# Two heads of a delta-rule recurrence: block-diagonal 128-column squares, or compact 64-column ones with one product per head

### Which function is being tuned?

```python
def step(S, inp):
    r_t, w_t, k_t, v_t, kk_t, a_t = inp
    sa = jnp.einsum('bdhvk,bdhk->bdhv', S, -kk_t)
    S = S * w_t[..., None, :] + sa[..., :, None] * (kk_t * a_t)[..., None, :] + v_t[..., :, None] * k_t[..., None, :]
    y = jnp.einsum('bdhvk,bdhk->bdhv', S, r_t)
    return S, y
```

### What was edited?

The squares keep 64 columns: head one on partitions 0 to 63, head two on partitions 64 to 127. Each product becomes two, one in the upper left quarter of the array and one in the lower right. The transposes become products of that kind with a unit matrix. The products whose results hold two parts (128 + 64 columns) get 64 + 64 and go in groups of four chunks instead of two. The operands are written in one VectorE operation rather than one for each half. ScalarE no longer spreads v, nothing is zeroed, and x stays where it is.

```diff
+    def per_head(eng, o, lhs_t, rhs, start=True, stop=True):
+
+        for p0, p1 in heads:
+            mm = eng.matmul(o[p0:p1], lhs_t[p0:p1], rhs[p0:p1], start=start, stop=stop)
+        return mm
...
-    plan = [(0, "b_ar", *g) for g in PAIRS] + [(0, "k_ar", *g) for g in PAIRS]
+    plan = [(0, "b_ar", *g) for g in GROUPS] + [(0, "k_ar", *g) for g in GROUPS]
...
-                    width = P + CH if what in BY_DVE else P
+                    width = P if what in BY_DVE else CH
...
-                            mm = eng.matmul(o, B.b_bd[e_][:, c, :], B.ar[e_][:, c, :], start=True, stop=True)
+                            mm = per_head(eng, o, B.b[e_][:, c, :], B.ar[e_][:, c, :])
...
-                            mm = eng.transpose(o, TOKENS[what][0][e_][:, c, :], m.ident[:, :])
+                            mm = per_head(eng, o, TOKENS[what][0][e_][:, c, :], m.unit[:, :])
...
-                        mm = eng.matmul(m.bank(g)[:, P * j:P * j + P], B.abt[:, c0 + j, :], B.dd[:, c0 + j, :],
-                                        start=True, stop=True)
+                        mm = per_head(eng, m.bank(g)[:, CH * j:CH * j + CH], B.abt[:, c0 + j, :], B.dd[:, c0 + j, :])
...
-                            mm = eng.transpose(m.bank(3 + g)[:, P * j:P * j + P], B.dt[0][:, c0 + j, :], m.ident[:, :])
+                            mm = per_head(eng, m.bank(3 + g)[:, CH * j:CH * j + CH], B.dt[0][:, c0 + j, :], m.unit[:, :])
...
-                eng.matmul(m.bank(n % 6)[:, 0:P], B.b_tok[e_][:, x, :], B.cc[e_][:, x, :], start=True, stop=False)
-                eng.matmul(m.bank(n % 6)[:, 0:P], B.k_tok[e_][:, x, :], B.v_tok[:, x, :], start=False, stop=False)
+                o = m.bank(n % 6)[:, 0:CH]
+                per_head(eng, o, B.b_tok[e_][:, x, :], B.cc[e_][:, x, :], start=True, stop=False)
+                per_head(eng, o, B.k_tok[e_][:, x, :], B.v_tok[:, x, :], start=False, stop=False)
...
-            for p0, p1 in heads:
-                eng.activation(B.v_bd[p0:p1, :, p0:p1], chunks(v)[p0:p1], ACT.Copy).then_inc(vbd_ready, 1)
...
-                for p0, p1 in heads:
-                    ch(eng.tensor_tensor(B.k_bd[e_][p0:p1, :, p0:p1], chunks(B.kd[e_])[p0:p1], chunks(B.x3[e_])[p0:p1],
-                                         ALU.mult))
+                ch(eng.tensor_tensor(B.k_[e_], chunks(B.kd[e_]), chunks(B.x3[e_]), ALU.mult))
...
-            eng.dma_start(m.parked, m.x[:, :, :]).then_inc(parked, 16)
...
-            zero_mixing_buffers(eng, Chain(eng, pool), B)
```

More of the change, by code:

```diff
@@ L108, in __init__ @@
         self.block = sb("block", [P, 7, P])
-        self.level = sb("level", [P, 6, P])
-        self.tri = sb("tri", [P, 2, P])
+        self.level = sb("level", [P, 6, CH])
+        self.tri = sb("tri", [P, 2, CH])
+        self.unit = sb("unit", [P, CH])
         self.trid = sb("trid", [P, 2, CH])
@@ L243, in stage_prologue @@
     rows = [m.take(512) for i in range(2)]
+    triangle, wide = m.take(2, P), m.take(P)
     ada, loads = ada_view(m), param_loads(d, 0)
@@ L268, in _ @@
             for i in range(2):
-                ch(eng.tensor_copy(m.tri[:, i, :], m.block[:, 6, :]))
-            ch(eng.affine_select(out=m.tri[:, 0, :], in_=m.tri[:, 0, :], compare_op=ALU.is_ge, fill=0.0,
+                ch(eng.tensor_copy(triangle[:, i, :], m.block[:, 6, :]))
+            ch(eng.affine_select(out=triangle[:, 0, :], in_=triangle[:, 0, :], compare_op=ALU.is_ge, fill=0.0,
                                  base=-1, pattern=[[1, P]], channel_multiplier=-1))
-            ch(eng.affine_select(out=m.tri[:, 1, :], in_=m.tri[:, 1, :], compare_op=ALU.is_ge, fill=0.0,
+            ch(eng.affine_select(out=triangle[:, 1, :], in_=triangle[:, 1, :], compare_op=ALU.is_ge, fill=0.0,
                                  base=-1, pattern=[[-1, P]], channel_multiplier=1))
@@ L340, in _ @@
             for i in range(6):
-                ch(eng.tensor_tensor(m.level[:, i, :], m.block[:, i + 1, :], m.block[:, i, :], ALU.subtract))
+                ch(eng.tensor_tensor(wide, m.block[:, i + 1, :], m.block[:, i, :], ALU.subtract))
+                ch(eng.tensor_tensor(m.level[:, i, :], wide[:, 0:CH], wide[:, CH:P], ALU.add))
+            ch(eng.tensor_tensor(m.unit[:, :], m.ident[:, 0:CH], m.ident[:, CH:P], ALU.add))
             for i in range(2):
-                ch(eng.tensor_tensor(m.trid[:, i, :], m.tri[:, i, 0:CH], m.tri[:, i, CH:P], ALU.add))
-                ch(eng.tensor_tensor(m.trid[:, i, :], m.trid[:, i, :], m.ident[:, 0:CH], ALU.add))
-                ch(eng.tensor_tensor(m.trid[:, i, :], m.trid[:, i, :], m.ident[:, CH:P], ALU.add))
+                ch(eng.tensor_tensor(m.tri[:, i, :], triangle[:, i, 0:CH], triangle[:, i, CH:P], ALU.add))
+                ch(eng.tensor_tensor(m.trid[:, i, :], m.tri[:, i, :], m.unit[:, :], ALU.add))
             eng.wait_ge(sections, 4)
@@ L461, in mixing_buffers @@
     m.used = 0
-    b.a_tok, b.k_tok = ([m.take(NCH, P) for _ in range(2)] for _ in range(2))
     b.par, b.wc, b.by_tok = m.take(19), m.take(2, NCH), m.take(TILES, 2)
-    padding = m.take(2 * T + 6)
-    b.pad, b.tmp = padding[:, 0:T + 4], padding[:, T + 4:]
+    b.pad, b.tmp = m.take(T + 4), m.take(T + 2)
     b.v, b.nkk, b.ws = m.take(T), m.take(T), m.take(3, P)
[L467 to L475, removed]
+    b.s_in, b.s_fin = m.take(2, CH), m.take(2, CH)
+    b.ar, b.b_rb = ([m.take(NCH, P) for _ in range(2)] for _ in range(2))
+    b.b, b.k_ = ([m.take(NCH, CH) for _ in range(2)] for _ in range(2))
+    b.a_tok, b.k_tok, b.akt, b.rkt, b.dt = ([m.take(NCH, CH) for _ in range(2)] for _ in range(5))
+    b.v_tok, b.abt, first = (m.take(NCH, CH) for _ in range(3))
+    b.other = [first, b.dt[1]]
+    b.a, b.rt = [t[:, :, 0:CH] for t in b.ar], [t[:, :, CH:] for t in b.ar]
+    b.b_tok, b.rbt = [t[:, :, 0:CH] for t in b.b_rb], [t[:, :, CH:] for t in b.b_rb]
     free_w = m.w[:, 3:5].rearrange("p s k c -> p (s k c)")
@@ L479, in mixing_buffers @@
     b.k = m.ya[:, KB - 1, :]
[L480 to L486, removed]
+    b.q, b.e, b.sig, b.x3 = ([m.take(T) for _ in range(2)] for _ in range(4))
+    b.rate = [b.gate, b.ys]
     b.kd = [b.kds, b.v]
-    b.abt = parked[:, 4 * T:6 * T].rearrange("p (c t) -> p c t", t=P)
-    b.dd, b.xx, b.gg = b.b_bd[0], b.k_bd[0], [b.b_bd[1], b.k_bd[1]]
+    b.dd, b.xx, b.gg = b.b[0], b.k_[0], [b.b[1], b.k_[1]]
     b.yy, b.cc, b.states = b.a_tok, b.akt, b.dt
@@ L492, in mixing_buffers @@
     return b
[L495 to L499, removed]
 def stage_lowrank(m, l):
@@ L586, in stage_rwkv @@
     heads = ((0, CH), (CH, P))
-    TOKENS = {"a_tok": (B.a_bd, B.a_tok), "b_tok": (B.b_bd, B.b_tok), "k_tok": (B.k_bd, B.k_tok)}
-    plan = [(0, "b_ar", *g) for g in PAIRS] + [(0, "k_ar", *g) for g in PAIRS]
+    TOKENS = {"a_tok": (B.a, B.a_tok), "b_tok": (B.b, B.b_tok), "k_tok": (B.k_, B.k_tok)}
+    plan = [(0, "b_ar", *g) for g in GROUPS] + [(0, "k_ar", *g) for g in GROUPS]
     plan += [(0, w, *g) for w in ("a_tok", "b_tok", "k_tok") for g in GROUPS]
     plan += [(0, "gate", 0, LAT), (0, "gate", LAT, CTX)]
-    plan += [(1, "b_ar", *g) for g in PAIRS]
+    plan += [(1, "b_ar", *g) for g in GROUPS]
     plan += [(0, "v_tok", *g) for g in GROUPS]
@@ L595, in stage_rwkv @@
     plan += [(0, "akv", *g) for g in GROUPS]
-    plan += [(1, "k_ar", *g) for g in PAIRS] + [(1, "k_tok", *g) for g in GROUPS]
+    plan += [(1, "k_ar", *g) for g in GROUPS] + [(1, "k_tok", *g) for g in GROUPS]
     plan += [(0, "dd", *g) for g in GROUPS] + [(1, "akv", *g) for g in GROUPS]
@@ L612, in stage_rwkv @@
     post = [(0, "yy", *g) for g in GROUPS] + [(0, "cc", *g) for g in GROUPS] + [(1, "yy", *g) for g in GROUPS]
-    post += [(0, "gr", *g) for g in PAIRS] + [(1, "cc", *g) for g in GROUPS] + [(1, "gr", *g) for g in PAIRS]
+    post += [(0, "gr", *g) for g in GROUPS] + [(1, "cc", *g) for g in GROUPS] + [(1, "gr", *g) for g in GROUPS]
     def post_count(n, by_dve):
@@ L624, in state_after, with cols, over @@
         return B.s_in[:, e_, :] if (i, c) == (NCTX - 1, 1) else B.states[e_][:, chunk_of(e_, i + 1, c), :]
-    def cols(bank, w, n=P):
+    def per_head(eng, o, lhs_t, rhs, start=True, stop=True):
+        for p0, p1 in heads:
+            mm = eng.matmul(o[p0:p1], lhs_t[p0:p1], rhs[p0:p1], start=start, stop=stop)
+        return mm
+    def cols(bank, w, n=CH):
         return bank[:, 0:n * w].rearrange("p (c t) -> p c t", t=n)
-    def over(mask, w, n=P):
+    def over(mask, w, n=CH):
         return mask.unsqueeze(1).to_broadcast([P, w, n])
@@ L679, in _ @@
                     src = d["state_rwkv"][0].rearrange("l e (b i) v k -> l e i b v k", i=2)[l, e_, i, hp]
-                    eng.dma_start(B.s_in[p0:p1, e_, p0:p1], src).then_inc(s_in, 16)
+                    eng.dma_start(B.s_in[p0:p1, e_, :], src).then_inc(s_in, 16)
             for i in range(3):
@@ L687, in _ @@
                 for i, (p0, p1) in enumerate(heads):
-                    eng.dma_start(out[l, e_, i, hp], B.s_fin[p0:p1, e_, p0:p1]).then_inc(stored, 16)
```

(69 more changed lines are left out.)

25 lines of the change are left out of this document (8 added, 17 removed).

### What did one profiled run look like?

The page is one execution under the profiler, slowest core; times in us unless marked ns, Lnnn a source line. Parts: engine busy times, 40 slices in busy tenths (PEclk is TensorE's granted clock), DMA queues, the critical chain, the costliest instruction groups (busy, mean ns, idle before and its releaser), DMA issues. The chain is left out here.

```text
span 7905.3 us, 75801 instructions
## 1 busy us (share of the span) xinstructions
PE 6305.0 (80%) x27114; PEld 3400.4 (43%) x27114; DVE 4216.3 (53%) x9695; ACT 1317.7 (17%) x2837; POOL 2536.7 (32%) x2704
## 2 busy tenths in 40 slices
PE   7888888889765777777978888888896667777778
PEld 4776777445432111111247767774454311111112
DVE  4545554610279777764145455546105887777541
ACT  3323332100111000000033233321001110000000
POOL 1000000000035777777610000000000567777765
PEclk9999999999888999999999999999998889999999
DMA  2000000132389999999920000001212999999998
GB/s 96 11 12 16 13 11 11 47 110 82 115 299 326 409 409 409 407 404 409 388 102 11 12 17 13 11 11 47 62 56 59 335 374 409 409 409 406 404 389 320
DMA packets 673306, 1549.50 MB, mean 196 GB/s; under 512 B 57122, under 2 KB 318904, under 8 KB 672440
## 3 DMA queue, kind: packets, MB, share of 16 engines
q0 software_dynamic: 368640, 1342.34, 43.2%
q1 hardware_dynamic: 303536, 201.94, 8.5%
q10 hardware_dynamic: 776, 0.28, 0.0%
HBM read 1535.45 MB, written 8.91 MB: 195 GB/s over the span
## 5 line engine op out<-in xcount | busy, mean ns | idle before, releaser
L2027 PE MATMUL ps<-arena,w 128*32 128x512 f32 x5120 | 2272.8, 599 | 683.9 <-DMA arena<-peer_v,arena 674.3
L1914 DVE CUSTOM_DVE_ANT_0 arena<-arena,ps 128x1024 f32<-128x1024 f32 x1280 | 1536.7, 1220 | 799.7 <-DMA arena<-peer_u,arena 770.2
L2027 PEld LDWEIGHTS ps<-arena,w 128*32 128x32 f32 x5120 | 457.4, 109 | 2476.2 <-DMA arena<-peer_v,arena 1644.1
L1813 POOL DMA_INDIRECT arena<-peer_u,arena x1280 | 1214.7, 949 | 825.7 <-issue 464.3
L449 PE MATMUL ps<-h,w 128*128 128x512 f32 x4032 | 1167.9, 450 | 268.1 <-issue 132.0
L1825 POOL DMA_INDIRECT arena<-peer_v,arena x1280 | 1219.9, 953 | 435.6 <-issue 298.0
L449 PEld LDWEIGHTS ps<-h,w 128*128 128x128 f32 x4032 | 643.0, 198 | 793.8 <-issue 667.8
L939 POOL COPY x<-ident 128x1280 f32<-128x1280 f32 x16 | 20.0, 1252 | 2348.0 <-DVEq L1009 2348.0
L1975 ACT ACTIVATE arena<-arena 128x4 f32<-128x4 f32 x320 | 66.1, 207 | 2752.7 <-DVEq L1919 2752.7
L1424 DVE TENSOR_TENSOR arena<-arena,ps 128x640 f32<-128x640 f32 x48 | 39.4, 821 | 675.8 <-PE ps L1386 398.9
L1672 POOL IOTA arena<- 128x16 int32 x2 | 0.3, 141 | 1142.8 <-POOLq L83 1142.8
(11 more groups left out here) (342 smaller groups left out, 8595.6 us busy)
## 6 DMA issues: line engine op xcount, KB each, us to landing
w<-w_in SPq DMA_DIRECT2D x132, 512.0 KB, 4.0
arena<-ada_w SPq DMA_DIRECT2D x24, 2048.0 KB, 10.5
w<-peer_wq SPq DMA_DIRECT2D x64, 512.0 KB, 9.3
arena<-peer_u,arena POOLq DMA_INDIRECT x1280, 15.9
arena<-peer_v,arena POOLq DMA_INDIRECT x1280, 16.0
w<-w_a_out SPq DMA_DIRECT2D x16, 512.0 KB, 3.5
w<-w_out SPq DMA_DIRECT2D x16, 512.0 KB, 3.7
x_parked<-x SPq DMA_DIRECT2D x2, 2560.0 KB, 11.4
```

Of the source, the lines that this page charges most:

```text
L1813: eng.indirect_dma_start(ub[:, n % RING, :], None, ut, off).then_inc(u_in[n % RING], 16)
L1914: eng.tensor_tensor_reduce(ub[:, r, :], ub[:, r, :], token_rows[:, :], 1.0, 0.0, ALU.mult, ALU.add, hid[:, i:i + 1]).then_inc(u_free, 1)
L2027: mm = eng.matmul(sums[32 * j:32 * j + 32, c0:c0 + 512], wide[:, j, 32 * k:32 * k + 32], vb[:, r, c0:c0 + 512], start=(k == 0), stop=(k == ...
```

### How long did it take before?

| | |
|---|---|
| time, median of 3 runs | 7905.93 us (7905.88 to 7906.82) |
| the profiled execution: own time | 7907.01 us |
| its span | 7905.3 us |
| TensorE products (PE) busy | 6305.0 us, 80%, 27114 records |
| weight loads (PEld) busy | 3400.4 us, 43% |
| VectorE (DVE) busy | 4216.3 us, 53% |
| ScalarE (ACT) busy | 1317.7 us, 17% |
| GpSimd (POOL) busy | 2536.7 us, 32% |
| mean granted TensorE clock | 0.945 |
| from one body's unit-column copy on POOL to the next | 158 us (156.8 idle and 1.25 busy) |

### What happened to the run time?

The kernel now needs 8.3% less time.

| | before | after |
|---|---|---|
| median of 4 runs | 7906.38 us (7905.88 to 7907.31) | 7253.67 us (7251.17 to 7259.43) |
| span of the profiled execution | 7905.3 us | 7249.4 us |
| PE busy, records | 6305.0 us, 27114 | 5720.1 us, 43754 |
| DVE busy | 4216.3 us | 3867.2 us |
| ACT busy | 1317.7 us | 1142.5 us |

The ratio is 0.9175, with a 95% interval of 0.9159 to 0.9191: the kernel is 652.7 us faster.

The account below looks back on a forecast made before the run. TensorE was taken to bound nearly everything in the recurrence body, run 16 times. Savings of 10, 8, 8, 5 and 3 us made 34 us a body, about 545 us, plus 10 us elsewhere: 7350 us, range 7200 to 7780 us.

Parts of the forecast that it names:

- That the corners overlap: TensorE in the recurrence body: both corners run at once, so a product costs about 112 ns instead of 222.
- The sequential steps: Steps of the recurrence body: from 1.34 us to near 0.8 us each, 19 x 0.5, giving 10 us a body.
- The hand-over term: Sequential steps: TensorE needs 0.67 us, but the hand-over to VectorE and back holds a step near 0.8 us.
- The levels of the inverse: Inverse in the recurrence body: three hand-overs hold a level near 4.2 us instead of 5.86, 5 x 1.6, 8 us.
- The products before and after the inverse: Recurrence body: products before the inverse save 8 us, some of it waits; products after it save 5 us.
- a turn would cost as before: Turns in the recurrence body: four records instead of one, yet with overlap about the same time as now, about 125 ns.
- Wide products: 192-column products in the recurrence body: with overlap 222 ns instead of 340.
- the sum: Products before the inverse: 40 wide ones save 4.6 us, 20 others 2.2 us, plus some waits, 8 us.
- VectorE's six dropped half-width operations: Recurrence body: dropping six 0.82 us operations removes most of a 1.96 us wait and a like one earlier, 3 us.
- Parking x in DRAM and zeroing the buffers: Work that lay beside other work: dropping it was given 10 us of the kernel.
- The way to the other side: Recurrence body: corners run one after the other, 12 us x 16 lost, near 8100 us; slower given 0.19.

### Why was the prediction right?

**Main cause.** TensorE bounded the recurrence body (in the five levels of the inverse it was busy 28.0 of 29.0 us), and the change halves what it takes there, because the two heads' products lie in different quarters of the array and run at the same time. A product of one head alone takes as long per record as about half of the old full-array record: with both heads in one quarter the records followed at 59.1 ns at full clock, against 111 ns for the old ones, but there are four instead of two, so nothing is won. In opposite corners, issued alternately, they follow at 30.2 ns. With the overlap taken away the kernel took 9398.06 us, slower than the 7906.38 us before; with it 7253.67 us. Part of that distance is a lower clock, which was 0.50 in most of the recurrence of that run. At full clock the loss of overlap would cost 1592 x 28.9 ns = 46 us in a body, and for the 240 wide records (8.98 us for 80 in one quarter, 4.62 in two) 13 us more: an estimate of 59 x 16 = 944 us, a time near 8200 us, still slower than before.

**That the corners overlap** was read from products of half the array's rows in the kernel before: three groups of four records, the last on the other row half, took 2.53 us, one group 1.34. It was the step on which everything hung, and it held. The Trainium skill says in "TensorEngine Tiling (Array Packing)", Tiling Modes, that different tiles can load weights and multiply in parallel. The 30.2 against 59.1 ns agree.

**The sequential steps** were said to drop from 1.34 to about 0.8 us each, held up by the hand-over to VectorE and back, which gave 10 us a body. A full step dropped to 0.70 us, near the 0.67 us that the prediction had for TensorE alone, and the stretch by 11.8 us. The hand-over term was wrong: two directions alternate, and TensorE shows no wait in all 440 records (12.97 us busy of 12.97).

**The levels of the inverse** were said to stop near 4.2 us because of three hand-overs, 8 us a body. They run at 3.54 us, in which TensorE has no pause, and gave 11.3 us. Here too the hand-overs were over-priced. The work comes in three groups of chunks, and while one is handed over TensorE has another: it waited 0.70 us in the whole stretch of 17.75 us.

**The products before and after the inverse** were put at 8 and 5 us and gave 10.4 and 6.3. That a turn would cost as before, though it went from one record to four, held: ten turns took 1.26 us and now 1.33. Wide products were priced at 222 ns instead of 340; 20 of them now take 4.42 us, 221 ns each. In the products before the inverse TensorE's busy time fell by 7.4 us, not far from the 6.8 us of the sum, and its idle time by 3.0 us, for which the sum had 1.2. A wait of 2.87 us for VectorE's emptying of the banks is gone. Whether VectorE's smaller load or the larger groups of four chunks removed it was not separated.

**VectorE's six dropped half-width operations** were given 3 us, by two waits of TensorE for it. The wait at the first product fell from 1.96 to 1.63 us only, and is now for ScalarE, which empties the last projection from PSUM: the work taken off VectorE uncovered the next releaser. The earlier one, before a turn among the projections, fell from 2.06 to 1.20 us. Together that is 1.2 us. The stretch became 1.6 us shorter, the rest being the first projection, which took 10.23 us instead of 10.66, at a granted clock of 0.86 instead of 0.83.

**Parking x in DRAM and zeroing the buffers** were given 10 us and gave nothing: from the first product of the low-rank stage to the first of the recurrence it was 34.9 us before and 35.4 us after.

So the terms forecast 34 us a body where 41.1 were measured, and 7350 us where the time was 7253.67. The direction and the mechanism were right. The error is mostly in pricing waits that overlap hid: of the 7.1 us, 3.3 lie in the levels, 2.4 and 1.3 in the products before and after the inverse and 1.8 in the steps, less 1.4 for VectorE's operations and 0.3 in the closing part.

**The way to the other side**, corners one after the other with a time near 8100 us, was priced fairly as far as records go: by the pace measured with both heads in one quarter the estimate above gives 8200. What it missed is that such a kernel also lost the clock, and took 9398 us.

### What carries over to other kernels?

When two small products share an engine that bounds the stage, put them in different quarters of the array and alternate them in program order. Runs of 8 records in one corner instead of 2 cost 173 us here. Runs of 20 made the kernel 8% slower than the one it replaced, in large part by a lower clock. A product of half the size in every direction is not faster by itself: count its records, and look for rows of the trace where products on different halves already overlap. Before a hand-over is priced as a limit, look whether independent work is queued behind it; if the engine's row shows no idle time, the limit is still its own work.

### What did the runs show of the hardware that was not expected?

- **Column halves are enough.** With both heads on the same rows and on different column halves, 120 turns took 3.62 us at full clock, as in opposite corners. The Trainium skill, in "TensorE: Matmul & The Clock Gate", Part 3, says that weight loads overlap running products only when the row group differs. Here the pace of records with their weight loads did not depend on it, and the measurement decides. Both heads read the same data in that run, and whether this matters was not tried.
- **Starts leave the program order.** With runs of 8 records, products of one corner started at 692.73, 692.79 and 692.85 us, ahead of turns of the other corner that stand before them in the program and started at 692.74, 692.80 and 692.85. The Trainium skill, in the same Part 3 of "TensorE: Matmul & The Clock Gate", says that products are in order in start and end; in the starts of this trace they are not. With runs of 8 and of 20 the reach is about 2.4 records.
- **A busy TensorE can lose its clock.** In the changed kernel the steps took 13.05 us in all 16 bodies, and the granted clock read in them and in the products after the inverse is 1.00. With both heads on the same rows the same records, without a pause, ran at 0.50 and 0.55; 0.50 is the lower level of 1.2 GHz. With both in one quarter it was 0.50 in the levels, in the products after them and in the steps. With runs of 20 in each corner it was 0.50 in the products after the inverse (29.05 us), and came back to 0.91 in the steps, which alternate corners (14.11 us). With runs of 8 it was 1.00 in the products after the inverse, but 0.88 in the steps that were read in one body, and they took 14.6 instead of 13.05 us in half of the bodies. The Trainium skill, in "TensorE: Matmul & The Clock Gate", Part 1, ties the clock to how busy the engine has been; the profile shows TensorE as busy in all these stretches, and the clock was not the same. No run here shows what sets it, nor why it fell in some stretches of a body and not in others.
